# A two-layer hybrid decoder step on Trainium2: gate steps earlier, early head loads, the last tile's norms moved, and fewer look-ups

## The chip, the core and the metric

The kernel runs on one core of one Trainium2 chip. The metric is the device time of one execution, in microseconds; TensorE, VectorE (DVE), ScalarE (ACT), GpSimd (POOL) and SyncE (SP) are the core's engines, and SP issues nearly all transfers.

## What is computed

One inference step of a two-layer trunk for two groups: a prompt of 1024 tokens and 8 samples of one new token with 4096 cached keys. Per layer, one projection feeds four mixers (retention, mLSTM, gated delta rule, sparse attention), then follow the output projection and a feed-forward network. All is fp32.

```python
h = rmsnorm(x);  z = h @ w_in[l]                 # columns split among the heads
o_ret = retention(rope(q), rope(k)/8, v, S)      # S = S*g + k v^T
o_ml  = mlstm(q, k/8, v, i, f, C, n, m)          # log-space gates, C = g*C + w k v^T
o_g   = gated_delta(l2(q), l2(k), v, decay, beta, S)  # after a causal conv of width 4
o_n   = nsa(q, gates, kv, cache, ..., rel_bias)  # _t5_bias(rel_bias, distance)
y = concat(headnorm(o_ret)*silu(g), headnorm(sig(o)*o_ml), headnorm(o_g)*silu(g), o_n)
x = x + rmsnorm(y @ w_out[l]);  x = x + rmsnorm(convffn(rmsnorm(x)))
# _t5_bias: bucket 31 holds every distance of 1024 and more
```

## The kernel before

Each layer runs six stages one after another: project_in, recurrent_prompt, recurrent_sample, nsa_prompt, nsa_sample, dense. A stage is a block in which every engine has its own written list of instructions; the engines meet by semaphores, and the next stage begins when all engines are through and the stage's transfers have landed.

**project_in** (line 470) computes z in 8 column chunks (order CHUNKS) of nine row tiles, eight of the prompt and one of the samples. A step n = 9 i + t takes some 5 us on TensorE; the weights are split into a high and a low part (`zi_whi`, `zi_wlo`), and three products per part pair are summed. ScalarE or VectorE puts a tile out into one of NZO = 8 buffers `zi_z`, and SP stores it to z in memory at its step (line 667); the rotation reuses a buffer NZO steps later. Between the steps lie the causal convolution (POOL, stored by `conv_store`) and the gate steps. The table GATES says at which n each engine does which gate step: SP's "load" reads gate columns back from z, VectorE makes logarithms (L427) and a running maximum ("scan", L443), TensorE sums and turns them (L368 to L382). In layer 0 the stage starts with the look-up of position biases, `look_up_sample` (L699): a one-hot table times the bias table, for 32 groups of 128 cached keys, then the rest (L702).

**recurrent_prompt** (line 2447) runs 8 tiles of 128 tokens through the three recurrences, in a software pipeline. SP issues (prompt_sync, line 1768) heads of tile 0, tables, rows, heads of tile 1, values_in(0), rows_in(1), gains, values_in(1), and then `beside`, some 80 loads for the sample, before it enters the tile loop, whose first act is the heads of tile 2. TensorE and VectorE wait for a tile's heads (`heads_in`), tables (`tables_in`) and rows. A tile ends with squares on ScalarE (`head_sums`, L2057), a power on POOL (L1865), twelve scalings on ScalarE (L2092), a multiply with the gains on VectorE (`gained`, L2299), and SP's store to y_mix (L1843). Behind the loop VectorE scales the final states (L2438 to L2444).

**recurrent_sample** (line 2586) does one step of the three recurrences for 32 rows (8 samples x 4 heads). A state lies as 128 partitions x 16 rows x 64 columns. VectorE multiplies a state by a selected vector (`dot`, L2669) and reduces over the 16 rows (L2670) to `part`; TensorE's `collect` (L2625) sums groups of partitions. Between these, TensorE turns the prompt's keys for the next stage (`prompt_turns_pe`, L2797, L2801) and computes the compressed keys (L2808). Its callbacks `past`, `innovation`, `first_output`, `outputs` stand at places in the sequence of turns. **nsa_prompt** stores what the stages before left.

Of the kernel before, what the change touches and what calls it, by code (L numbers as in the profile page):

```python
# [15 lines left out]
F32 = mybir.dt.float32  # L16
# [7 lines left out]
P = 128  # L24
# [88 lines left out]
def program(nc, io):  # L113
    with ExitStack() as ctx:
# [30 lines left out]
        for l in range(DEPTH):  # L145
            env["gates"] = KeptGates(nc, l)
# [139 lines left out]
class FirstRows:  # L286


    def __init__(self, nc, ctx, conv, turned, high, low, out):
# [4 lines left out]
        self.seen = (high("fr_seen0", [33, 2048]), low("fr_seen1", [33, 2048]))  # L294
# [17 lines left out]
KEPT_AT = 226016  # L312

# [9 lines left out]

class GateTiles:


    def __init__(self, at, skip, kept, ones):
        self.kept, self.qa, self.ones = kept, kept.qa, ones
        self.gates = at("g_in", [P, 16], skip=skip)
# [140 lines left out]
def project_in(kit, env, io, l, h_hi, h_lo):  # L470
# [6 lines left out]
    NBK, NZO, PART = 7, 8, 4  # L477
# [37 lines left out]
    with ExitStack() as c:  # L515
# [6 lines left out]
        raw_at = Place(nc, nc.sbuf_base, l)  # L522
# [9 lines left out]
        zo = sb("zi_z", [P, NZO, ZC])  # L532
        x_at = Place(nc, nc.sbuf_base, l)
# [7 lines left out]
        Q = GateTiles(raw_at, 4 * PART * ZC, env["gates"], tabs.ones)  # L541
# [7 lines left out]
        with nc.Block(no_gpsimd_drain=True) as b:  # L549
            @b.sync  # L550
            def _(sp):
# [28 lines left out]
                if FIRST:  # L580
# [10 lines left out]
                    for T in range(2):  # L591
                        seen(F.seen[T][:], io["c_onehot_dec"][:, 2048 * T:2048 * T + 2048])
# [55 lines left out]
                for i in range(NZ):  # L648
                    for t in range(TT):
# [19 lines left out]
                        if n - 2 in conv_scale:  # L669
                            conv_store(conv_scale[n - 2])  # L670
                        if n in conv_in:
                            conv_loads(conv_in[n])
                        if n in GATES["sp"]:
                            if GATES["sp"][n] == "load":
                                sp.wait_ge(S("lo_ready"), PART * 14)
                                for k in range(NZO):
                                    sp.wait_ge(S(f"z_stored{k}"), 16 * len(range(k, 4 * TT, NZO)))
                            gates_sync(kit, env, io, l, Q, sp, GATES["sp"][n])
                        if i + 2 < NZ and t == 5:
# [5 lines left out]
                sp.wait_ge(S("rows_stored"), 32)  # L685

            @b.tensor
            def _(pe):
# [163 lines left out]
            def _(dve):  # L852
# [71 lines left out]
                def sample_tables():  # L924
                    dve.wait_ge(S("sample_looked_up"), 1)
                    link(V.tensor_copy(tabs.slc[:].rearrange("p j h -> p (j h)"), ps[:, 4, 0:32 * H]))
# [61 lines left out]
                if FIRST:  # L988
                    page_rows()
# [739 lines left out]

class PromptTiles:  # L1730


    def __init__(self, nc, ctx, states, kept):
        def sb(name, *shape):
            return ctx.enter_context(nc.sbuf_tensor("r_" + name, [P, *shape], F32, allow_name_mangling=True))
        self.Sret, self.Caug, self.Sgdn, self.mprev = states.Sret, states.Caug, states.Sgdn, states.mprev
        self.zq, self.vr, self.vm, self.gz = sb("zq", 2, 4, 256), sb("vr", 2, 256), sb("vm", 2, H, HD + 1), sb("gz", 2, 3, 256)
        self.xq = sb("xq", 2, 8, HD)
        self.rope = sb("rope", NT, HD)
        self.upper, self.maskT = sb("upper", P), sb("maskT", P)  # L1740
        self.lev, self.lev0T, self.xi = sb("lev", STEPS + 1, P), sb("lev0T", P), sb("xi", 3, H)
        self.gains = sb("gains", 3, 256)
        self.kept, self.qa, self.fq, self.fk = kept, kept.qa, kept.fq, kept.fk
        self.brow = sb("brow", 2, 2, H, P)
        self.ta, self.tb, self.qk = sb("ta", 8, HD), sb("tb", 8, HD), sb("qk", 2, 8, HD)
        self.sqj = sb("sqj", 12, HD)
# [6 lines left out]
        self.den, self.th, self.smo, self.gain = sb("den", 2, H), sb("th", 3, 256), sb("smo", H, HD), sb("gain", 2, 3, 256)  # L1753
# [2069 lines left out]
```

## Time and profile before

| | us |
|---|---|
| three runs | 4074.05, 4089.0, 4096.01; median 4089.0 |
| the profiled run | 4070.88, its span 4069.1 |
| granted TensorE clock, mean of the span | 0.946 of full speed |
| recurrent_prompt, layer 0, from the page's timeline | 419.93 to 684.65 |
| recurrent_sample, layer 0 | 684.65 to 719.94 |

A row of the timeline gives the start, the duration, the engine, the line, the operation with its tiles and shapes, and in brackets the idle time of the engine before it with what ended that. "PEld" is TensorE's load of a stationary operand; "SPq" is SP issuing a transfer. An fp32 matmul shows up as two pieces.

### The profile page before, as it was taken

To read this page: it belongs to the slowest core of one execution; us is meant where nothing else is said; L and a number is where in the kernel's file an instruction comes from. 1 tells how busy PE (TensorE), PEld (TensorE's weight loads), DVE (VectorE), ACT (ScalarE), POOL (GpSimd) and SP (SyncE) were. 2 spreads that over 40 slices of the span, in tenths; PEclk is the share of its full clock that TensorE was granted. 3 is DMA by queue.
4 is the path that set the end of the run, shared out by engine and by line. 5 is a ranking of instruction groups with operands and counts; after the bars stand their busy time and mean duration, and the time that the engine had idled before them with its cause. 6 is when DMAs were issued, how large, how long until landed. Compare 5 with 4: busy or idle time off the path is not lost. (4 is left out here: it accounts for less than half of the span.)

```text
span 4069.1 us, 55149 instructions
## 1 busy us (share of the span) xinstructions
PE 3674.9 (90%) x22004; PEld 3149.9 (77%) x22004; DVE 1938.8 (48%) x3751; ACT 1259.3 (31%) x2863; POOL 411.7 (10%) x288
## 2 busy tenths in 40 slices
PE   8999796779899999999979988958797999999998
PEld 7888686446578999987668877844465799999875
DVE  4235587554354333335532456866444443333455
ACT  3111364442232212134431114635322321211333
POOL 0054001002110000000001540010120100000000
PEclk9999898799999999999989998978898999999999
DMA  4443333225242222265453433331343322222653
GB/s 135 156 158 121 115 100 97 58 80 226 99 150 65 79 63 78 64 221 191 160 174 108 159 118 115 93 100 45 133 181 118 132 70 63 79 63 77 225 183 131
DMA packets 302618, 486.49 MB, mean 120 GB/s; under 512 B 66818, under 2 KB 228642, under 8 KB 297806
## 3 DMA queue, kind: packets, MB, share of 16 engines
q1 hardware_dynamic: 297754, 415.85, 32.2%
q0 software_dynamic: 4608, 67.11, 4.1%
q8 instruction: 175, 2.87, 0.3%
q14 instruction: 81, 0.66, 0.1%
HBM read 386.39 MB, written 107.61 MB: 121 GB/s over the span
## 5 line engine op out<-in xcount | busy, mean ns | idle before, releaser
L1338 PE MATMUL ps<-h_hi,fu_hi 128*128 128x344 f32 x2112 | 682.9, 323 | 11.5 <-DVE h_lo L1562 7.3
L1340 PE MATMUL ps<-h_hi,fu_lo 128*128 128x344 f32 x2112 | 678.4, 321 | 0.0
L1339 PE MATMUL ps<-h_lo,fu_hi 128*128 128x344 f32 x2112 | 678.1, 321 | 0.0
L735 PE MATMUL ps<-zi_whi,h_hi 128*128 128x468 f32 (+1 forms) x1152 | 439.4, 381 | 15.5 <-DVE zi_wlo L866 12.7
L1338 PEld LDWEIGHTS ps<-h_hi,fu_hi 128*128 128x128 f32 x2112 | 398.5, 189 | 15.6 <-DVE h_lo L1562 7.8
L1340 PEld LDWEIGHTS ps<-h_hi,fu_lo 128*128 128x128 f32 x2112 | 399.3, 189 | 0.0
L1339 PEld LDWEIGHTS ps<-h_lo,fu_hi 128*128 128x128 f32 x2112 | 398.5, 189 | 0.0
L739 PE MATMUL ps<-zi_wlo,h_hi 128*128 128x468 f32 (+1 forms) x1024 | 388.4, 379 | 0.0
L740 PE MATMUL ps<-zi_whi,h_lo 128*128 128x468 f32 (+1 forms) x1024 | 388.1, 379 | 0.0
L1364 PE MATMUL ps<-fd_whi,fd_fhi 128*128 128x512 f32 x704 | 277.6, 394 | 15.0 <-DVE fd_flo L1579 14.2
L1366 PE MATMUL ps<-fd_whi,fd_flo 128*128 128x512 f32 x704 | 276.1, 392 | 0.0
L1365 PE MATMUL ps<-fd_wlo,fd_fhi 128*128 128x512 f32 x704 | 275.6, 391 | 0.0
L735 PEld LDWEIGHTS ps<-zi_whi,h_hi 128*128 128x128 f32 x1152 | 220.6, 191 | 45.9 <-DVE h_lo L862 13.0
L740 PEld LDWEIGHTS ps<-zi_whi,h_lo 128*128 128x128 f32 x1024 | 195.9, 191 | 25.8
L739 PEld LDWEIGHTS ps<-zi_wlo,h_hi 128*128 128x128 f32 x1024 | 196.3, 192 | 24.8
L1573 DVE TENSOR_TENSOR fd_wlo<-w_ahead,fd_whi 128x1024 fp32r<-128x1024 f32 x88 | 107.8, 1225 | 177.7 <-ACT fd_whi L1427 177.7
L1652 DVE TENSOR_TENSOR fu_f<-fu_c,ps 128x344 f32<-128x344 f32 x132 | 67.2, 513 | 238.7 <-PE ps L1340 186.3
L1640 DVE TENSOR_SCALAR fu_c<-fu_g,fu_side 128x1024 f32<-128x1024 f32 x44 | 33.1, 753 | 301.6 <-ACT fu_g L1472 301.5
L866 DVE TENSOR_TENSOR zi_wlo<-zi_raw,zi_whi 128x468 fp32r<-128x468 f32 (+1 forms) x128 | 94.3, 744 | 165.5 <-ACT zi_whi L796 164.6
L1364 PEld LDWEIGHTS ps<-fd_whi,fd_fhi 128*128 128x128 f32 x704 | 133.0, 189 | 51.3 <-DVE fd_wlo L1573 18.6
L806 ACT ACTIVATE zi_z<-ps 128x468 f32<-128x468 f32 (+1 forms) x64 | 35.8, 559 | 427.9 <-PE ps L740 427.6
L1472 ACT ACTIVATE fu_g<-ps 128x344 f32<-128x344 f32 x132 | 60.1, 457 | 348.5 <-PE ps L1340 348.5
(624 smaller groups left out, 6810.6 us busy)
## 6 DMA issues: line engine op xcount, KB each, us to landing
w_ahead<-w_ffn_down SPq DMA_DIRECT2D x44, 1024.0 KB, 5.9
z<-zi_z SPq DMA_DIRECT2D x112, 234.0 KB
zi_h<-z SPq DMA_DIRECT2D x64, 384.0 KB, 4.7
f_all<-fu_f SPq DMA_DIRECT2D x44, 516.0 KB, 3.4
w_ahead<-w_ffn_gate SPq DMA_DIRECT2D x44, 512.0 KB, 4.8
w_ahead<-w_ffn_up SPq DMA_DIRECT2D x44, 512.0 KB, 6.0
fd_raw<-w_ffn_down SPq DMA_DIRECT2D x22, 1024.0 KB, 5.7
zi_raw<-w_in SPq DMA_DIRECT2D x24, 936.0 KB, 5.5
```

Of the source, the lines that this page charges most:

```text
L735: nc.tensor.matmul(out, rows_hi, w_hi[i % 2][:, k, c0], start=(k == 0), stop=False)
L739: nc.tensor.matmul(out, rows_hi, w_lo[i % 2][:, k, c0], start=False, stop=False)
L740: m = nc.tensor.matmul(out, rows_lo, w_hi[i % 2][:, k, c0], start=False, stop=(k == KD - 1))
L866: V.tensor_tensor(w_lo[i % 2][:, k, 0:span(i)], raw[:, part(i, k), 0:span(i)], w_hi[i % 2][:, k, 0:span(i)].bitcast(F32), ALU.subtract).th ...
L1338: nc.tensor.matmul(out, up_hi[f % 2][:, j, k, :], h_hi[:, k, seg], start=(k == 0), stop=False)
L1339: nc.tensor.matmul(out, up_hi[f % 2][:, j, k, :], h_lo[:, k, seg], start=False, stop=False)
L1340: m = nc.tensor.matmul(out, up_lo[f % 2][:, j, k, :], h_hi[:, k, seg], start=False, stop=(k == KD - 1))
L1364: nc.tensor.matmul(out, hi, w_hi[:, q, part], start=(f == 0), stop=False)
L1365: nc.tensor.matmul(out, hi, w_lo[:, q, part], start=False, stop=False)
L1366: m = nc.tensor.matmul(out, lo, w_hi[:, q, part], start=False, stop=(f == NF - 1))
L1573: V.tensor_tensor(w_lo[:, q], raw(pp)[:, f % 2], w_hi[:, q].bitcast(F32), ALU.subtract).then_inc(S("w_low"), 1)
L1652: V.tensor_tensor(fo[:, f % 4, seg], cv[:, f % 2, seg], ps[:, bank(f, 1, s), 0:SEG], ALU.mult).then_inc(S("up_read"), 1)
```

## The change

1. `look_up_sample`: one matmul for the 16 groups of the farther 2048 keys, copied 16 times by VectorE; 16 matmuls for the nearer ones.
2. project_in: the gate steps stand earlier; output buffers fall from 8 to 5, and the gates' tiles get their room; `conv_store` stands before the step's z store; at steps 66 and 70 SP issues 16 loads for recurrent_prompt (heads of tiles 0 and 1, tables, rows), into room of the raw weights.
3. recurrent_prompt: these loads are gone from it, and TensorE and VectorE don't wait for heads, tables or rows in tiles 0 and 1. The last tile's sums of squares (two of its three groups), power, scalings, gains, state scalings and store leave the stage.
4. recurrent_sample: takes these in; `dot` becomes `chosen`, one multiply of the selected vector with the partition map, after which TensorE sums 16 accumulating products with the state; the order on VectorE and TensorE is new. nsa_prompt issues the last y store.

```diff
-    NBK, NZO, PART = 7, 8, 4
+    NBK, NZO, PART = 7, 5, 4
-    GATES = {"sp": {54: "load", 65: "decay", 70: "max"}, "pe": {58: "sums", 61: "rows", 63: "max", 65: "ends", 68: "mu"},
-             "act": {55: "softplus", 60: "exps", 67: "shifts"},
-             "dve": {55: "start", 56: "logs", 59: "cols", 62: "scan", 64: "max", 66: "shifts", 69: "rows"}}
+    GATES = {"sp": {38: "load", 58: "decay", 68: "max"}, "pe": {47: "sums", 52: "rows", 57: "max", 61: "ends", 65: "mu"},
+             "act": {42: "softplus", 52: "exps", 65: "shifts"},
+             "dve": {41: "start", 45: "logs", 50: "cols", 55: "scan", 60: "max", 62: "shifts", 66: "rows"}}
+    HEADS_AT, ROWS_AT = 66, 70
...
+                        if n - 2 in conv_scale:
+                            conv_store(conv_scale[n - 2])
                         z_wait(sp, n)
...
-                        if n - 2 in conv_scale:
-                            conv_store(conv_scale[n - 2])
...
+                        if n == HEADS_AT:
...
+                            early.load_heads(kit, env, io, sp)
+                        if n == ROWS_AT:
+                            sp.wait_ge(S("rows_stored"), 32)
+                            early.load_rows(kit, env, sp)
...
-                    for j in range(32):
-                        nc.tensor.matmul(ps[:, 4, j * H:j * H + H], F.seen[j // 16][:, j % 16:j % 16 + 16 * 127 + 1:16], F.rel[:], start=True, stop=True)
+                    nc.tensor.matmul(ps[:, 4, 0:H], F.far[:], F.rel[:], start=True, stop=True)
+                    for j in range(16, 32):
+                        nc.tensor.matmul(ps[:, 4, j * H:j * H + H], F.seen[:, j - 16:j - 16 + 16 * 127 + 1:16], F.rel[:], start=True, stop=True)
...
+    def load_heads(self, kit, env, io, sp):
...
+        for t in range(2):
...
+            ld(self.xq[:, t].rearrange("p h d -> p (h d)"), env["g_conv"][t * P:t * P + P, 0:512])
+            ld(self.zq[:, t, 0:2].rearrange("p a n -> p (a n)"), z[r0:r0 + P, RQ:RQ + 512])
+            ld(self.zq[:, t, 2:4].rearrange("p a n -> p (a n)"), z[r0:r0 + P, MQ:MQ + 512])
...
-    heads_in(0)
-    ldc = Loads(sp, S("tables_in"))
...
-    heads_in(1)
     values_in(0)
-    rows_in(1)
...
-        if t:
+        if 1 <= t < NT:
             sp.wait_ge(S("y_ready"), t)
...
-        if t == NT:
-            gained(p)
...
-                def collect(i, bank):
-                    pe.wait_ge(S("repT"), 1)
-                    nc.tensor.matmul(ps[0:R, bank, 0:HD], repT[:], part[:, i], start=True, stop=True).then_inc(S("collected"), 1)
+                def collect(i, st):
+                    for d in range(16):
+                        m = nc.tensor.matmul(ps[0:R, 7, i * HD:i * HD + HD], wsel[:, i, d, :], st[:, d, :], start=(d == 0), stop=(d == 15))
+                    m.then_inc(S("collected"), 1)
...
-                prompt_turns_pe(kit, env, pd, pe, {3: past, 6: innovation, 12: first_output, -1: lambda: None, -2: outputs})
+                prompt_turns_pe(kit, env, pd, pe, {4: past, 8: innovation, 12: second_output, -1: third_output, -2: lambda: None})
...
+                pool.wait_ge(S("last_sums"), 1)
+                nc.gpsimd.tensor_tensor(last.r12[:, 1], last.ss12[:, 1], mhalf[:, 0:12], ALU.pow).then_inc(S("last_r"), 1)
...
+                def last_scaled():
+                    act.wait_ge(S("last_r"), 1)
+                    for j in range(3 * H):
...
-                def dot(i, q, st, done):
-                    link(V.tensor_tensor(tmp[:], st[:], sel[:, q].unsqueeze(2).to_broadcast([P, 16, HD]), ALU.mult))
-                    link(V.tensor_reduce(part[:, i], tmp[:].rearrange("p d e -> p e d"), AX.X, ALU.add), S(done))
+                def chosen(i, q, done):
+                    link(V.tensor_tensor(wsel[:, i], sel[:, q].unsqueeze(2).to_broadcast([P, 16, R]),
+                                         repT[:].unsqueeze(1).to_broadcast([P, 16, R]), ALU.mult), S(done))
```

In `prompt_turns_pe` place -1 lies before the compress product (L2808) and -2 behind it.

## Rows read from the trace of the kernel before

**Rows 1.** The page, part 1: busy time, share of the span, instructions of each engine.

```profile
PE 3674.9 (90%) x22004; PEld 3149.9 (77%) x22004; DVE 1938.8 (48%) x3751; ACT 1259.3 (31%) x2863; POOL 411.7 (10%) x288
```

**Rows 2.** Busy time by stretch: us, each engine's busy time, PEclk, DMA share, GB/s.

```profile
684.70:718.30 33.60, 22.40 (x137) 19.30 (x137) 29.12 (x43) 8.27 (x16) 4.40 (x2) 0.75 0.54 135
44.00:88.00 44.00, 44.00 (x224) 38.42 (x225) 26.72 (x40) 17.56 (x27) 3.65 (x6) 0.95 0.34 105
```

**Rows 3.** Timeline (start, us, engine, line, operation), PE, the look-up.

```profile
28.32 14.03 PE L699 MATMUL ps<-fr_rel,fr_seen 33*128 33x4 f32 x64
```

**Rows 4.** Busy time by stretch, four column chunks, then the two with gates.

```profile
133.62:310.08 176.46, 176.46 (x833) 156.33 (x832) 57.02 (x84) 27.71 (x52) 58.99 (x31) 1.00 0.49 162
310.08:361.15 51.07, 48.10 (x215) 42.16 (x214) 28.17 (x49) 11.05 (x20) 24.59 (x14) 0.93 0.43 137
361.15:410.91 49.76, 46.48 (x213) 40.58 (x212) 32.09 (x65) 4.23 (x7) 23.33 (x13) 0.97 0.25 87
```

**Rows 5.** Groups by line on PE in 320:410: busy, mean ns, idle before.

```profile
L368 PE MATMUL ps<-g_qa,g_upper 128*128 128x64 f32 x2 | 0.7, 449 | 3.0 <-DVE g_qa L427 3.0
L376 PE MATMUL ps<-ident,g_scan 32*128 32x32 f32 x1 | 0.2, 243 | 2.3 <-DVE g_scan L443 2.3
```

**Rows 6.** One line's instructions (L443, ns min/median/max); then the timeline at 657.

```profile
L443 DVE TENSOR_TENSOR g_scan<-g_scan x14: 278/280/1895, 366.5 to 2389.0; 32x128 f32<-32x128 f32 x14
...
657.26 2.27 POOL L1865 TENSOR_TENSOR r_r<-r_ss,mhalf 128x12 f32<-128x12 f32 x1 [25.79 <-DVE r_ss L2432]
659.14 0.16 DVE L2321 TENSOR_TENSOR r_den<-r_den,g_qa 128x4 f32<-128x4 f32 x1
```

**Rows 7.** Timeline, the start of recurrent_prompt.

```profile
421.40 0.31 POOL L1859 MEMSET r_G<- 128x256 f32 x1
...
424.31 1.11 PE L1879 MATMUL ps<-ident,r_xq 128*128 128x128 f32 x4 [10.08 <-DMA r_zq<-z]
...
428.24 0.74 SPq L80 DMA_DIRECT2D r_vr<-z  x1
...
432.12 0.69 DVE L2339 TENSOR_TENSOR r_ta<-r_zq,r_rope 128x512 f32<-128x512 f32 x1 [11.64 <-DMA r_xi<-c_xi]
```

**Rows 8.** Timeline, the heads of tile 2 on SP and PE.

```profile
470.83 0.33 SPq L80 DMA_DIRECT2D r_xq<-g_conv  x1
...
478.30 1.12 PE L1879 MATMUL ps<-ident,r_xq 128*128 128x128 f32 x4 [5.26 <-DMA r_zq<-z]
```

**Rows 9.** Timeline, the end of recurrent_prompt.

```profile
670.43 10.76 SPq L1843 DMA_DIRECT2D y_mix<-r_y  x2
...
674.48 2.28 POOL L1865 TENSOR_TENSOR r_r<-r_ss,mhalf 128x12 f32<-128x12 f32 x1 [14.31 <-DVE r_ss L2432]
...
680.86 0.33 SPq L1843 DMA_DIRECT2D y_mix<-r_y  x1
...
684.65 3.51 POOL L2652 MEMSET c_wb<- 128x4096 f32 x1 [7.89 <-POOLq L110]
```

**Rows 10.** Timeline of recurrent_sample: DVE, then PE's compress product.

```profile
688.09 0.69 DVE L2677 TENSOR_TENSOR d_own<-d_every,d_dqm 128x512 f32<-128x512 f32 x1
...
690.66 1.23 DVE L2669 TENSOR_TENSOR d_tmp<-d_st,d_sel 128x1024 f32<-128x1024 f32 x1
691.92 1.86 DVE L2670 TENSOR_REDUCE d_part<-d_tmp 128x64 f32<-128x1024 f32 x1
...
702.79 7.41 PE L2808 MATMUL ps<-p_cT,c_wb 128*128 128x65 f32 x64
```

**Rows 11.** Timeline, the nearest rows to the new sums.

```profile
954.27 3.49 PEld L3370 LDWEIGHTS ps<-e_pages,e_ss 128*4 128x4 f32 x62
...
486.07 0.67 PE L1967 MATMUL ps<-r_rvp,r_XT 64*64 64x64 f32 x8
```

**Rows 12.** Timeline, a z tile put out on DVE and stored by SP.

```profile
325.70 0.64 DVE L881 COPY zi_z<-ps 128x468 f32<-128x468 f32 x1
...
330.75 0.50 SPq L667 DMA_DIRECT2D z<-zi_z  x1
```

More of the change, by code:

```diff
@@ L293, in __init__ @@
         self.xn = turned("fr_xn", [P, 2, D])
-        self.seen = (high("fr_seen0", [33, 2048]), low("fr_seen1", [33, 2048]))
+        self.far, self.seen = high("fr_far", [33, P]), low("fr_seen", [33, 2048])
         self.rest = out("fr_rest", [33, NDEC - PAST], skip=ZC * 4)
@@ L521, in project_in @@
         sq = sb("zi_sq", [P, 8, HD])[:]
-        raw_at = Place(nc, nc.sbuf_base, l)
+        early = env["early"]
+        assert early.at == nc.sbuf_base and early.end <= early.at + 4 * ZC * (3 * PART + KD)
         raw = sb("zi_raw", [P, 3 * PART, ZC])
@@ L590, in _ @@
                     seen = Loads(sp, S("seen_in"))
-                    for T in range(2):
-                        seen(F.seen[T][:], io["c_onehot_dec"][:, 2048 * T:2048 * T + 2048])
+                    seen(F.far[:], io["c_onehot_dec"][:, 0:P])
+                    seen(F.seen[:], io["c_onehot_dec"][:, 2048:PAST])
                     seen(F.rest[:], io["c_onehot_dec"][:, PAST:NDEC])
@@ L987, in _ @@
                         chunk(i, t)
[L988 to L989 removed]
+                        if FIRST and i * TT + t == NZ * TT - 2:
+                            page_rows()
         kit.clear()
@@ L1727, in turn_number, with __init__, sb, store @@
     return 4 * t + 1 + "gmrx".index(kind)
+LAST_AT = 200000
+class LastTile:
+    def __init__(self, nc, ctx, l):
+        at = Place(nc, LAST_AT, l)
+        def sb(name, *shape):
+            return at("r_" + name, [P, *shape])
+        self.y = ctx.enter_context(nc.sbuf_tensor("r_y", [P, 2, 12, HD], F32, allow_name_mangling=True))
+        self.o3, self.gain = sb("o3", 2, 3, H, HD), sb("gain", 2, 3, 256)
+        self.ss12, self.r12, self.sqj, self.den = sb("ss12", 2, 12), sb("r12", 2, 12), sb("sqj", 12, HD), sb("den", 2, H)
+        self.decay = sb("decay", H)
+    def store(self, kit, env, sp):
+        st = Loads(sp, kit.sem("last_stored"))
+        st(env["y_mix"][SEQ - P:SEQ, 0:768], self.y[:, 1].rearrange("p a n -> p (a n)"))
+        return st
@@ L1730, with __init__ @@
 class PromptTiles:
-    def __init__(self, nc, ctx, states, kept):
+    def __init__(self, nc, ctx, states, kept, early, last):
         def sb(name, *shape):
+            if nc.sbuf_base < early.end and nc.sbuf_base + 4 * math.prod(shape) + 32 > early.at:
+                ctx.enter_context(nc.sbuf_tensor("r_gap", [P, (early.end - nc.sbuf_base) // 4], F32, allow_name_mangling=True))
             return ctx.enter_context(nc.sbuf_tensor("r_" + name, [P, *shape], F32, allow_name_mangling=True))
         self.Sret, self.Caug, self.Sgdn, self.mprev = states.Sret, states.Caug, states.Sgdn, states.mprev
[L1737 to L1741, printed above, removed]
+        self.xq, self.zq, self.brow = early.xq, early.zq, early.brow
+        self.rope, self.upper, self.maskT, self.lev, self.lev0T, self.xi = early.rope, early.upper, early.maskT, early.lev, early.lev0T, early.xi
+        self.vr, self.vm, self.gz = sb("vr", 2, 256), sb("vm", 2, H, HD + 1), sb("gz", 2, 3, 256)
@@ L2149, in prompt_scalar @@
             m.then_inc(S("w_g"), 1)
-        if post:
+        if post and p < NT - 1:
             act.wait_ge(S("m_o"), p + 1)
@@ L2166, in prompt_scalar @@
             m.then_inc(S("mi"), 1)
-        if post:
+        if post and p < NT - 1:
             act.wait_ge(S("g_o"), p + 1)
@@ L2583, in store, with recurrent_sample @@
         return st
-def recurrent_sample(kit, env, io, l, data, pd):
+def recurrent_sample(kit, env, io, l, data, pd, last, states):
     nc, S, ps, ident, mhalf, kept = kit.nc, kit.sem, env["ps"], env["ident"], env["mhalf"], env["kept"]
@@ L2831, in prompt_turns_act @@
             g += 1
+    beside()
     act.wait_ge(S("p_ld2"), 16 * 10)
@@ L2856, in prompt_keys_dve, with nsa_prompt @@
     link(V.tensor_scalar(pd.kc[:, 0:NC], ps[:, 4, 0:NC], pd.peadd[:, 0:1], None, ALU.add), S("kc"))
-def nsa_prompt(kit, env, io, l, pd, data, states):
+def nsa_prompt(kit, env, io, l, pd, data, states, last):
     nc, S, ps, ident, y_mix = kit.nc, kit.sem, env["ps"], env["ident"], env["y_mix"]
@@ L3726, in mixers @@
         zq = c.enter_context(kit.nc.sbuf_tensor("p_zq", [P, NT, 320], F32, allow_name_mangling=True))
-        recurrent_prompt(kit, env, io, l, states, data, zk, zq)
+        last = LastTile(kit.nc, c, l)
+        recurrent_prompt(kit, env, io, l, states, data, zk, zq, last)
         kit.next_stage()
@@ L3731, in mixers @@
         pd = PromptData(kit.nc, c, wb, peadd, zk, zq)
-        recurrent_sample(kit, env, io, l, data, pd)
+        recurrent_sample(kit, env, io, l, data, pd, last, states)
         kit.next_stage()
-        nsa_prompt(kit, env, io, l, pd, data, states)
+        nsa_prompt(kit, env, io, l, pd, data, states, last)
         kit.next_stage()
```

158 lines of the change are left out of this document (96 added, 62 removed).

## The prediction

> **What bounds the kernel now.** The page comes first: TensorE is busy for 90% of the span [rows 1], so a change pays only where TensorE waits, or where it does work that can go. The chain of waits lies wholly in the last dense stage, which the change leaves alone, so it is no help. I went on to busy time by stretch. In project_in after the look-ups TensorE works without a gap (44.00 of 44.00 us), whereas in recurrent_sample it works for 22.40 of 33.60 us and VectorE for 29.12 [rows 2]: the first is bound by TensorE, the second by VectorE. Then came the timeline at each stage edge, for who starts last and what it waited for. The layers repeat each other, so one row of two stands, and I give layer 1's sum beside it.
>
> **1. The look-up, layer 0 only.** 32 fp32 matmuls make 64 pieces in 14.03 us, 0.219 each [rows 3]. The change keeps 1 + 16, so 15 x 2 x 0.219 = 6.6 us go. Behind them TensorE is full [rows 2], so nothing there absorbs the gain, unless the first weights arrive late; bounds 3 to 6.6, I take 6.6. One copy more on VectorE (a 128x64 broadcast) lies beside TensorE's work: 0.
>
> **2. The gate steps.** Four column chunks (nine tile steps each, some 5 us a step) without gates take 176.46 us, 44.11 each at full clock; the two that hold the gate steps take 51.07 and 49.76 [rows 4]. The excess is 6.96 + 5.65 = 12.6 us (layer 1: 12.2). Its rows are waits for VectorE, 3.0 and 2.3 us [rows 5], and a clock that falls to 0.93 and 0.97 over these chunks [rows 4]. The change loads the gates at step 38 instead of 54 and leaves more steps between hand-overs: from the load to the logarithms 7 instead of 2, from the scan to TensorE's turn of it 2 instead of 1; only the last of TensorE's waits for VectorE, the ends one step behind the maximum, keeps its distance. I expect the first two waits to go and the clock to stay up. TensorE's own gate matmuls, some 1.1 us a layer, stay, and so may half a microsecond at the ends. Gain 11.0 + 10.6 = 21.6; bounds 0 (every hand-over late again) to 24.8.
> The scan's 7 small operations normally take 0.28 us each but reached 1.895 [rows 6]; the moved scan may again lie beside GpSimd's convolution. Two steps, some 10 us, hide seven of them even at a mean of 1.2.
>
> **3. The start of recurrent_prompt.** TensorE begins at 424.31 after 10.08 us of waiting, and VectorE at 432.12 after 11.64, on the last of the stage's table loads; GpSimd's clears end at 421.7 [rows 7]. With tables and the first two tiles loaded inside project_in, VectorE can start at 421.75, 10.4 us earlier (layer 1: 9.9). That is not all kept. SP's queue still holds values_in(0), which starts at 428.24 and moves to 421.74, and then some 80 sample loads, and only behind them the heads of tile 2, issued at 470.83; for these TensorE already waits 5.26 us [rows 8]. So what is gained at the front is handed back there, except by what SP's queue itself advances: 428.24 - 421.74 = 6.5, and two row issues fewer, 0.9, makes 7.4 (layer 1: 7.0). A longer wait there may drop the clock; I take off 1 us for each layer. Gain 6.4 + 6.0 = 12.4; bounds 8 to 20 (10.4 + 9.9).
> The moved loads are 16 issues on SP at steps 66 and 70 of project_in, between stores; each is 0.4 to 0.7 us, 6 to 10 us in all, which the output buffers must bridge (rival D).
>
> **4. The tail of recurrent_prompt.** The store of the last tile but one is issued at 670.43. Then come squares, GpSimd's power from 674.48 for 2.28, the scalings, the gain, the last store at 680.86, and the next stage starts 3.79 us behind that, at 684.65 [rows 9]. All of it from the squares on leaves the stage, and the end is now the earlier store plus the same 3.79: 674.2. VectorE's and ScalarE's own rests (the sample's columns, up to some 672.5) stay below that. Gain 684.65 - 674.2 = 10.4, twice 20.8; bounds 18 to 21.
>
> **5. recurrent_sample.** VectorE sets its length: its work runs from the stage's start at 684.65 [rows 9] to 718.3 [rows 2], 33.7 us. It loses four products and reduces, 1.23 + 1.86 each [rows 10], and gets four multiplies of 128x512, at 0.69 as the one of that size there: 4 x (3.09 - 0.69) = 9.6 us less on VectorE. Then it waits for TensorE, which gets four sums of 16 accumulating fp32 matmuls, 32 pieces each, in place of one matmul. No row has this shape. Bounds: 62 loads of 4 columns in 3.49 us (0.056 a piece, 1.8 us a sum), and the 64 pieces of the compress product in 7.41 (0.116, 3.7 us) [rows 10, 11]; eight 64x64 pieces took 0.67 [rows 11], some 0.07 with the run-out, and with 32 columns the case is nearest to these: I take 2.0 us a sum. TensorE's new order from the stage's start: first sum 6.75 to 8.75, turns to 11, second sum to 13.3, turns to 15.5, third to 17.5, turns to 18.6, and the fourth, which VectorE's chain of products of 1.23 us and multiplies of 0.69 makes ready at 17.2, to 20.6. The last stands ahead of the compress product now, so that starts at 20.6 instead of 18.1 and ends at 28.0. With the key bias and the value turn behind it the stage's VectorE ends near 30 instead of 33.7. Gain 3.6 a layer, 7.2 in all; at 1.8 a sum 8.4, at 3.7 a loss of 3 a layer (each further microsecond of a sum counts four times on TensorE); the sign turns at about 2.9.
> The last tile's twelve scalings lie on ScalarE and its power on GpSimd, between the turns' copies; ScalarE is busy 8.27 of 33.60 us [rows 2] and has room for them. The gain product and the decays go to VectorE in its wait for TensorE: 0. The last y store goes into nsa_prompt beside other stores: 0.
> A rule that speaks against this: two-input operations of VectorE beside GpSimd's power ran at their normal price, 0.16 us at 659.14 inside the power that runs from 657.26 for 2.27, though the scan at 1.895 shows that a long GpSimd operation can hold VectorE up [rows 6]. The Trainium skill, SBUF — State Buffer, "SBUF: two separate sides", says that a VectorE operation with two SBUF inputs and a GpSimd operation that reads SBUF keep each other out for a whole instruction. By that the outer product beside the moved power would wait up to 2.28 us in each layer and the sum would be 4 us smaller (rival E).
>
> **The sum.** 6.6 + 21.6 + 12.4 + 20.8 + 7.2 = 68.6 us. The profiled run took 4070.88 us (its span 4069.1), so 4002.3 on it; but it lies 18 us below the median of the three runs, 4089.0, and against that the sum gives 4020.4.
>
> **Rivals.** A (0.15): the queue behind the sample loads lets TensorE catch up, or the clock costs nothing, so the starts give their 20 us: 4013. B (0.18): a sum costs 3.7 us, as recurrent_sample runs partly at half clock (its granted clock is 0.75 [rows 2]): 68.6 - 2 x (3.6 + 3) = 55 us, 4034. C (0.12): the gates are late again at their new place (the loads at step 38 come beside the convolution's, the evictions before them on VectorE): half of 21.6 is lost, 4031. D (0.04), the slower side: output buffers fall from 8 to 5. SP already comes late to a store: a tile whose copy out begins at 325.70 is sent off at 330.75 [rows 12]. With five buffers a tile's buffer must be free 5 x 5.07 = 25 us later. Once a store lands later than that, eviction, then TensorE, stalls in each of 144 tiles, and a stall of more than 68.6 / 144 = 0.48 us a tile eats the whole gain; at 1 us a tile the time is 4164. Against it: 5 us late and some 2 us of flight are far from 25. E (0.05): the ports keep VectorE out as said above: 4024. F (0.04), the change doesn't do what it says: the starts still wait at `cleared` and the heads give nothing, 56 us, 4033. The forecast has 0.42.
>
> **How the numbers follow.** Runs vary by 22 us, so the median can lie 10 us off by itself. The likeliest is 4020. B with C gives 68.6 - 13 - 11 = 44.6, 4044; A with sums at 1.8 us gives 4012, and a median as low as the profiled run stood takes off up to 18 more, 3994. The range is 3988 to 4048. A measurement tells about 0.5% from no change, 20 us: a time under 4068.6 is faster. Of the rivals only D and a meeting of B, C and F come near it. Faster 0.90, same 0.06, slower 0.04.
>
> **What would show it.** The look-up with 34 pieces in 7.4 us; chunks of 44 to 45 us throughout project_in, no wait of TensorE for a gate tile; VectorE's first operation of recurrent_prompt about 2 us behind the stage's start, but a wait of 8 us instead of 5.3 for the heads of tile 2; 3.8 us from the store of tile 6 to the next stage; recurrent_sample some 31.7 us long, the sums at 0.06 to 0.07 a piece. I am wrong if the sums exceed 3 us, if evictions wait for stores, or if a stage behind takes the gain back.

## The result and the profile after

| | before | after |
|---|---|---|
| median, us | 4089.7 | 4042.6 (4038.4 to 4043.1, 4 runs) |
| ratio | | 0.9892, 95% interval 0.9873 to 0.9911 |
| profiled run, its span | 4070.88, 4069.1 | 4042.56, 4040.8 |

The change is faster, by 47 us; the forecast was 69. The direction and the range hold (4042.6 in 3988 to 4048), the forecast gain is nearly half too large. Stage lengths from the timeline of three traces (each ends where the next stage's first clear or product starts):

| us | before L0 | after L0 | after again L0 | before L1 | after L1 | after again L1 |
|---|---|---|---|---|---|---|
| project_in | 419.9 | 412.4 | 412.1 | 373.3 | 370.6 | 371.7 |
| recurrent_prompt | 264.7 | 245.6 | 246.3 | 265.0 | 243.9 | 247.1 |
| recurrent_sample | 35.3 | 33.1 | 33.2 | 35.7 | 31.4 | 31.4 |
| nsa_prompt | 172.1 | 180.1 | 180.7 | 175.2 | 180.1 | 180.1 |
| nsa_sample | 224.6 | 233.8 | 233.8 | 228.1 | 230.0 | 230.5 |
| dense | 947.3 | 951.1 | 949.9 | 927.9 | 928.6 | 927.6 |

Between the first two traces the three changed stages lose 56.9 us and the three unchanged ones gain 28.6. So two questions are open: why 56.9 instead of 68.6, and what lengthens stages that the change doesn't touch.

**The look-up**, timeline of PE (after; this answers to [rows 3]):

```profile
30.16 0.38 PE L748 MATMUL ps<-fr_rel,fr_far 33*128 33x4 f32 x2
30.40 7.07 PE L750 MATMUL ps<-fr_rel,fr_seen 33*128 33x4 f32 x32
```

64 pieces in 14.03 became 34 in 7.31 (30.16 to 37.47), as forecast.

**The column chunks**, busy time by stretch as in [rows 2] and [rows 4]; these chunks start with steps 36, 45, 54 and 63, and TensorE's gate steps lie in the last three:

```profile
220.38:264.52 44.14, 44.14 (x209) 39.06 (x208) 22.07 (x33) 8.42 (x16) 24.18 (x14) 1.00 0.59 188
264.52:314.27 49.75, 46.58 (x216) 40.78 (x215) 22.29 (x39) 9.74 (x17) 26.85 (x15) 0.97 0.47 157
314.27:359.02 44.75, 44.75 (x213) 39.35 (x211) 32.17 (x46) 7.66 (x14) 22.33 (x12) 1.00 0.43 148
359.02:403.10 44.08, 44.08 (x211) 39.11 (x209) 21.28 (x51) 4.02 (x7) 20.34 (x12) 1.00 0.45 148
```

The two long chunks (51.07 and 49.76) are gone; one of 49.75 has come, an earlier one (steps 45 to 53; the expectations below name it by step 44, the step just before it). The groups by line on PE in 220:412 say why (last: idle time before, with what ended it):

```profile
L786 PE MATMUL ps<-zi_whi,h_hi 128*128 128x468 f32 (+1 forms) x290 | 109.7, 378 | 3.2 <-DVE zi_wlo L917 3.2
...
L403 PE MATMUL ps<-g_qa,g_upper 128*128 128x64 f32 x2 | 0.3, 245 | 0.0
...
L411 PE MATMUL ps<-ident,g_scan 32*128 32x32 f32 x1 | 0.2, 247 | 0.0
```

The waits for gate tiles of [rows 5] are zero; in layer 1 one of 0.39 us for `g_scan` stayed. In their place stands one of 3.2 us for the split of the raw weights (`zi_wlo`), which no gate step touches. With 2.4 us more of TensorE's own time (46.58 for 44.14; the granted clock fell to 0.97) it makes up the 5.6 us of that chunk.

**The end of project_in.** Timeline of PE, SP and POOL, from the last product of the stage to the first work of the next:

```profile
402.31 1.87 SPq L356 DMA_DIRECT2D r_brow<-r_rows  x4
403.10 0.38 PE L788 MATMUL ps<-zi_wlo,h_hi 128*128 128x464 f32 x1
404.23 0.78 SPq L685 DMA_DIRECT2D g_conv<-zi_xc  x1
405.05 0.33 SPq L708 DMA_DIRECT2D z<-zi_z  x1
412.37 0.53 POOL L1918 MEMSET r_vm<- 128x520 f32 x1 [12.15 <-POOLq L110]
```

The stage ends 9.27 us behind that product; before it was 6.08 (layer 1: 9.94 and 6.08). The four row loads stand ahead of the last stores: 1 MB that must land too. The transfers issued in 402.2:411 landed so (DMA issues: KB each, median us from issue to landing):

```profile
r_brow<-r_rows SPq DMA_DIRECT2D x4, 256.0 KB, 5.6
g_conv<-zi_xc SPq DMA_DIRECT2D x1, 384.0 KB, 6.8
```

**recurrent_prompt**, start and end (timeline; these answer to [rows 7, 8, 9]):

```profile
414.26 0.69 DVE L2402 TENSOR_TENSOR r_ta<-r_zq,r_rope 128x512 f32<-128x512 f32 x1 [1.08 <-POOL r_G L1922]
453.29 0.33 SPq L80 DMA_DIRECT2D r_xq<-g_conv  x1
460.30 0.33 PE L1943 MATMUL ps<-ident,r_xq 128*128 128x128 f32 x1 [5.00 <-DMA r_zq<-z]
654.15 0.33 SPq L1906 DMA_DIRECT2D y_mix<-r_y  x1
657.94 3.51 POOL L2708 MEMSET c_wb<- 128x4096 f32 x1 [14.53 <-POOLq L110]
```

VectorE starts 1.9 us behind the stage's start (12.2 before). The heads of tile 2 are issued 40.9 us behind it instead of 50.9, and the wait for them is 5.00. In the second trace of the changed kernel it is longer:

```profile
460.35 1.11 PE L1943 MATMUL ps<-ident,r_xq 128*128 128x128 f32 x4 [9.11 <-DMA r_zq<-z]
```

The end of this wait, though, lies 47.9 and 48.3 us behind the stage's start in the two traces, where the two traces of the kernel before have 58.4 and 57.3 with waits of 5.26 and 8.99. The loads set its end; how long it is depends on when TensorE comes to it, in both kernels. From the store of tile 6 to the next stage it is 3.79.

**recurrent_sample** (timeline of PE, DVE and POOL; the sums stand where [rows 10, 11] gave the bounds):

```profile
664.70 3.62 PE L2681 MATMUL ps<-d_st,d_wsel 128*32 128x64 f32 x32 [0.74 <-DVE d_wsel L2737]
664.88 1.23 DVE L2733 TENSOR_TENSOR d_tmp<-d_sel,d_every 128x1024 f32<-128x1024 f32 x1
664.93 3.31 POOL L2710 TENSOR_TENSOR r_r<-r_ss,mhalf 128x12 f32<-128x12 f32 x1 [3.48 <-DVE r_ss L2752]
...
671.10 1.97 PE L2681 MATMUL ps<-d_st,d_wsel 128*32 128x64 f32 x32
```

A sum is 1.97 us (0.061 a piece); the first one of layer 0 took 3.62, at a granted clock of 0.50 (stretch 664.70 to 668.32), the lower level, 1.2 GHz. The clock had stood there from 646 on, with TensorE idle for 6.20 us at the stage's edge. The short wait just in front is not the reason: in layer 1 the first sum stands behind a wait too, and took 1.97 at a granted clock of 1.00.

```profile
2677.43 1.97 PE L2681 MATMUL ps<-d_st,d_wsel 128*32 128x64 f32 x32 [1.08 <-DVE d_wsel L2737]
```

VectorE's outer product, which began just ahead of GpSimd's power, kept its 1.23 us [rows 10]; the power took 3.31 instead of 2.28 [rows 9], and nobody waited for it.

**The unchanged stages.** Busy time by stretch, nsa_prompt of both layers, before and then after:

```profile
719.99:892.06 172.07, 143.08 (x764) 78.75 (x764) 102.34 (x317) 88.33 (x245) 0.00 (x0) 0.90 0.13 38
2737.89:2913.12 175.23, 144.37 (x764) 79.31 (x764) 102.35 (x317) 88.20 (x245) 0.00 (x1) 0.89 0.13 37
```

```profile
691.00:871.13 180.13, 151.80 (x764) 83.30 (x764) 102.36 (x317) 88.30 (x245) 0.00 (x1) 0.84 0.13 38
2702.10:2882.20 180.10, 150.33 (x764) 82.55 (x764) 102.35 (x317) 88.32 (x245) 0.00 (x0) 0.85 0.13 38
```

VectorE and ScalarE work as long as before, to 0.1 us; only TensorE is slower, by 6 to 9 us, at a granted clock of 0.84 for 0.90. What was lost there is clock.

### The profile page after: what moved, and what is told of

Its sections match the earlier page's. It is cut to its first block and busy times, and to the rows that moved or that the text cites. A ratio compares the mean times of both kernels' runs of the same rounds, so it can differ in the third digit from the quotient of the medians.

```text
span 4040.8 us, 55537 instructions
## 1 busy us (share of the span) xinstructions
PE 3699.9 (92%) x22214; PEld 3166.8 (78%) x22214; DVE 1930.3 (48%) x3746; ACT 1259.5 (31%) x2863; POOL 415.1 (10%) x288
## 3 DMA queue, kind: packets, MB, share of 16 engines
q8 instruction: 176, 2.88, 0.3%
## 5 line engine op out<-in xcount | busy, mean ns | idle before, releaser
L1692 DVE TENSOR_SCALAR fu_c<-fu_g,fu_side 128x1024 f32<-128x1024 f32 x44 | 33.2, 754 | 302.8 <-ACT fu_g L1524 302.7
```

## The experiments

Theory: the split of the weights is late because the convolution ahead of it on VectorE and GpSimd got later, and the row loads lengthen the stage's end. A disturbed chain has several links, so most runs move one of them. Ratios are against the kernel before, on the same chip.

### The changed kernel and the kernel before, once more

No edit. For the changed kernel:

> The changed kernel once more, as the measure for the next three and for a second trace. Theory: the stages behind recurrent_sample that the change leaves alone (nsa_prompt, nsa_sample, dense) took 22.7 + 5.9 us longer in its first profile than in the profile of the kernel before only because TensorE was granted less clock there (0.80 and 0.83 in two stretches of nsa_prompt of layer 0, against 0.91 and 1.00); then their lengths differ between two traces of the same code by several us too, with the clock. Rival: the change itself lengthens them (the last y store, the order of SP's stores); then nsa_prompt is again 180 us in both layers. Time 4042 by both.

Measured: 4041.2 us, ratio 0.9903 (0.9887 to 0.992); first long chunk 51.4 (layer 1: 50.0), the stage's other lengths in the table above. For the kernel before:

> The kernel before once more, for a second trace. Theory: the stages that the change leaves alone vary with the granted clock from one execution to the next; in the first trace of this kernel nsa_prompt and nsa_sample fell on a high clock (172.1 and 175.2, 224.6 and 228.1 us), and this one lies nearer to the 176 to 183 and 227 to 234 that four of the five traces with the change show. Rival: the change lengthens them; then the lengths of the first trace come again within 1 to 2 us.

Measured: one run, 4089.0 us; nsa_prompt 181.8 in layer 0, though 172.1 in its first trace, and the same 175.2 in layer 1. The gain and the new long chunk come back. The length of nsa_prompt isn't tied to the change in one trace: code that is the same takes 172 or 182. Against this second trace of the kernel before, the first one of the changed kernel loses 58.4 us in the three changed stages and gains 13.6 in the others, not 28.6; half of that difference was the first trace's.

### Where the gates begin

```diff
-             "dve": {41: "start", ...
+             "dve": {40: "start", ...
```

> VectorE's first gate step moves from step 41 to step 40, so that it lies ahead of GpSimd's convolution products and not beside them; nothing else. Theory: beside those products single operations of 0.19 us took 1.7 to 1.9, both engines were held, the convolution's tail came late, and the split of the next weights stood behind it on VectorE; TensorE waited 3.2 us and its clock fell. Then the column chunk of 49.75 us becomes about 45.5 (layer 1: 48.5 to 45), and the time falls by 7 to 8 us. Rival: the table that ScalarE loads for the softplus at step 42, and loads back for the convolution's tanh (1.28 us each), is what holds the chain: then no more than 1 us a layer goes.

Measured: 4039.4, ratio 0.9900 (0.9878 to 0.9923), 1.8 us below the changed kernel on the same chip, which is inside the spread of the runs (4030.0 to 4045.7). Chunks 51.4 and 46.8 instead of 51.4 and 50.0, and in layer 1 the next one grew to 51.2, by a new wait of 4.55 us for `g_scan`. VectorE's gate operations, though, have their short times again when they lie ahead of GpSimd's multiplies (timeline of DVE, first this run, then the changed kernel with the multiply beside it):

```profile
248.53 0.18 DVE L453 COPY g_qa<-g_zsm 128x32 f32<-128x32 f32 x1
249.03 0.18 DVE L455 TENSOR_SCALAR g_qa<-g_qa 128x32 f32<-128x32 f32 x1
```

```profile
253.77 8.25 POOL L816 TENSOR_TENSOR zi_h<-zi_h,zi_cw 128x768 f32<-128x768 f32 x4 [7.67 <-DMA zi_h<-z]
253.85 1.80 DVE L453 COPY g_qa<-g_zsm 128x32 f32<-128x32 f32 x1
255.97 1.72 DVE L455 TENSOR_SCALAR g_qa<-g_qa 128x32 f32<-128x32 f32 x1
```

0.18 became 1.8. That is a real cost of the place, but taking it away is not enough.

### The gates back where they were

The whole table GATES as before the change (see its diff); all else as changed.

> The changed kernel with the old places of all gate steps; buffers and early loads stay as changed. Theory: the move was worth the difference of the excess over 44.1 us of the chunks that hold gates, 12.6 to 6.3 us in layer 0 and 12.2 to 5.5 in layer 1: the time rises by 13 us. By the step of the prediction it would rise by 21.6. Rival: five buffers in place of eight make the old places dearer (a stalled store blocks an eviction): over 22 us, and chunks of over 51.1 us.

Measured: 4049.3, ratio 0.9928 (0.9912 to 0.9945), 8 us above the changed kernel. The chunk of steps 45 to 53 takes 48.1 (46.0) although no gate step is in it, and the two with gate steps 45.9 and 50.3 (45.6 and 49.8). So the gates' move is worth 8 us net, and the new wait isn't only theirs. One link is (timeline of ACT and PE; first this run, then the changed kernel):

```profile
266.14 0.85 ACT L863 ACTIVATE zi_xc<-zi_h 128x768 f32<-128x768 f32 x1 [9.65 <-DVE zi_h L938]
270.44 0.48 PE L786 MATMUL ps<-zi_whi,h_hi 128*128 128x468 f32 x1 [2.13 <-DVE zi_wlo L917]
```

```profile
265.89 0.96 DVE L938 TENSOR_TENSOR zi_h<-zi_h 128x768 f32<-128x768 f32 x1 [3.27 <-POOL zi_h L818]
266.92 1.28 ACT L863 ACT_TABLE_LOAD   x1 [7.38 <-issue]
268.21 0.85 ACT L863 ACTIVATE zi_xc<-zi_h 128x768 f32<-128x768 f32 x1
271.81 0.65 DVE L917 TENSOR_TENSOR zi_wlo<-zi_raw,zi_whi 128x468 fp32r<-128x468 f32 x1
272.51 0.48 PE L786 MATMUL ps<-zi_whi,h_hi 128*128 128x468 f32 x1 [3.17 <-DVE zi_wlo L917]
```

The softplus, now at step 42, takes ScalarE's table away from the convolution's tanh, which follows; the reload of 1.28 us stands between VectorE and the tanh, and the weight split behind the convolution on VectorE.

### The row loads one step earlier

```diff
-    HEADS_AT, ROWS_AT = 66, 70
+    HEADS_AT, ROWS_AT = 66, 69
```

> The four broadcast loads of the gate rows go from step 70 to step 69 of project_in. Theory: issued at 402.3 to 404.2, they (and the convolution's last store, queued behind their 1 MB) land last, so that the stage ends 9.3 us behind TensorE's last product (9.9 in layer 1) where it ended 6.1 behind it in the kernel before; then the distance falls to 6 to 6.5 and the time by about 7 us. Rival: the stage's end is set by the convolution's last store or the last z store by themselves, whatever is loaded: no change.

Measured: 4021.1, ratio 0.9854 (0.9837 to 0.987), 20 us below the changed kernel on the same chip. Timeline of SP and POOL:

```profile
396.41 1.88 SPq L356 DMA_DIRECT2D r_brow<-r_rows  x4
...
406.67 0.53 POOL L1918 MEMSET r_vm<- 128x520 f32 x1 [6.61 <-POOLq L110]
```

The stage ends 4.46 us (layer 1: 4.77) behind its last product, for 9.27 and 9.94. That is 10 of the 20 us. Against the first trace of the changed kernel (4042.56) this one (4028.64) loses 10.1 in the changed stages and 3.9 in the others; the last 6 us lie between the profiled runs and the medians, and no trace shows them.

### The convolution's store behind the step's store

```diff
-                        if n - 2 in conv_scale:
-                            conv_store(conv_scale[n - 2])
                         z_wait(sp, n)
...
+                        if n - 2 in conv_scale:
+                            conv_store(conv_scale[n - 2])
```

> The changed kernel with the convolution's store behind the step's z store again, as before the change; nothing else. The chunk that ends with step 44 is as long with the old gate places (48.1 us, layer 1 46.0) as with an earlier first gate step (51.4, 46.8), so neither the gates nor their place make it long. Theory: the store, issued some 5 us earlier, now flies with the next tile's loads of the convolution; GpSimd starts 1 to 2.6 us later relative to TensorE from the second tile on, and at step 44 its chain on VectorE holds the split of the next weights that TensorE waits for (3.2 us and a clock drop). Then this chunk falls from 49.8 to 51.4 to 44 to 45 us in layer 0 and from 48.5 to 50 to 44 to 45 in layer 1: 9 to 11 us. Rival: the five output buffers delay the evictions ahead of the chain; then nothing changes here.

Measured: 4038.5, ratio 0.9900 (0.9864 to 0.9937). The chunk stays long (49.7, 47.0): the place of this store is not what delays the split. By chance the run shows nsa_prompt at its shortest (busy time by stretch, layer 0):

```profile
693.86:863.99 170.13, 140.55 (x764) 76.99 (x764) 102.34 (x317) 88.24 (x245) 0.00 (x1) 0.91 0.14 41
```

Together with the earlier rows:

> The row loads at step 69 and the convolution's store behind the z store, together. Theory: both add up: 10 us at the end of project_in (the stage's end 4.5 us behind TensorE's last product was seen with the row loads at 69) and 9 to 11 in the chunk: 4041 - 20 = 4021 by the traces, or about 4011 if the 20 us that the row loads alone gave in time are kept. Rival: the last store, behind the last z store now, becomes the end of the stage and gives back up to 2 us a layer.

Measured: 4024.8, ratio 0.9879 (0.9836 to 0.9922); the end of the stage 5.82 (6.11) instead of 4.46 (4.77). The store's new place is worth 1.3 us a layer, at the stage's end.

### The heads of tile 2 ahead of the sample's loads

```diff
+    heads_in(2)
+    rows_in(2)
     beside(Loads(sp, env["kept"]))
     for t in range(NT + 1):
-        if t + 2 < NT:
+        if 1 <= t and t + 2 < NT:
```

> The changed kernel with the heads and rows of tile 2 issued ahead of the sample's 80 loads. Theory: SP's queue sets how much of the early start is kept; TensorE's wait for these heads (5.0 and 5.3 us, 9.1 in the second trace) goes, and with it a stretch at a clock of 0.78: recurrent_prompt gets 5 to 9 us shorter in each layer, 4041 - 10 to 18. Rival: SP now waits for tile 0 to free the buffers before it issues the sample's loads and the heads of tile 3, so that the wait moves to tile 3: no change, or some us lost.

Measured: 4016.5, ratio 0.9840 (0.9802 to 0.9877). Timeline of SP and PE:

```profile
421.30 0.32 SPq L80 DMA_DIRECT2D r_xq<-g_conv  x1
...
452.62 0.60 PE L1945 MATMUL ps<-ident,r_xq 128*128 128x128 f32 x4
```

Issued 11.3 us behind the stage's start instead of 40.9, and the wait is gone; recurrent_prompt takes 237.8 and 237.9 us instead of 245.6 and 243.9. The queue behind the sample's loads was the bound of that start, as the prediction had it.

### The old look-up, and fifteen small products

Queue 8 of the profile fetches instructions in pieces of 16 KB (2.88 MB in 176 pieces on the page, one for every 252 of TensorE's 44,428 instructions). Removing 30 pieces from the look-up moves all later fetches. The convolution's third tile is the one ahead of the late split. Where queue 8 stood during its load (DMA queues: packets, MB, share; the changed kernel, from the load's issue to the first multiply, then the run with the old look-up, likewise):

```profile
q1 hardware_dynamic: 1109, 2.36, 92.0%
q8 instruction: 1, 0.02, 0.8%
```

```profile
q1 hardware_dynamic: 1189, 2.21, 94.4%
```

All traces together bear this out. For the first three tiles of the convolution, both layers, 14 traces: with a fetch between issue and first multiply that took 7.03 to 9.59 us (54 loads, mean 8.0), without one 6.29 to 7.91 (30 loads, mean 7.0). No fetch falls there in the two traces of the kernel before and in the three runs below that shift the fetches; one falls on each of these loads in the other nine. A tile's load is also issued only when the tile before is through (`x_silu`), so late tiles make the next load late.

The old look-up in the changed kernel (32 matmuls, two tables):

> The changed kernel with the old look-up of 32 products; nothing else. In seven traces the loads of a convolution tile land 6.3 to 7.2 us after their first issue where no fetch of 16 KB of instructions (queue 8 of the profile) falls in between, and 7.1 to 9.6 where one does; before the change none falls on tiles 1 and 2, with the change one falls on tiles 0, 1 and 2 in both layers. Theory: it is TensorE's program that is fetched, in steps of 256 instructions, so that 60 instructions fewer ahead of them (30 pieces, each with its load) and 240 more in recurrent_sample shift the fetches onto these loads; then, with the 60 back, the fetches leave tiles 1 and 2, the chunk that ends with step 44 takes 44 to 45 us in both layers, and what the look-up costs (6 us) is about paid: 4038 to 4043. Rival: the late chain has another cause (buffers, addresses); then the chunks stay at 48 to 51 and the time rises by 6 us to 4047.

Measured: 4043.7 (six runs from 4037.7 to 4069.1), ratio 0.9922 (0.9897 to 0.9947). The fetch has left the tile, the load is issued as early as in the kernel before (67.8 in the table below) with the first multiply 7.5 us behind, and still the chunk takes 48.5 (48.3). Timeline of POOL and DVE in it:

```profile
266.37 1.88 POOL L817 TENSOR_TENSOR zi_h<-zi_h 128x768 f32<-128x768 f32 x1
266.58 1.70 DVE L457 TENSOR_SCALAR g_qa<-g_qa 128x32 f32<-128x32 f32 x1
...
269.44 0.95 DVE L937 TENSOR_TENSOR zi_h<-zi_h 128x768 f32<-128x768 f32 x1
```

GpSimd is through at 268.25, 11.9 us behind its first multiply, no slower than before. VectorE isn't ready: its gate operations, five of eight at 1.2 to 1.8 us beside GpSimd, then a split and an output tile stand ahead of its own addition, which starts 1.19 us late. Half of the theory holds. Fifteen small products instead, which move the fetches back without the old look-up:

```diff
                     turn(0)
+                    for j in range(15):
+                        nc.tensor.matmul(ps[0:H, 4, 200 + 4 * j:204 + 4 * j], F.rel[:], F.rel[:], start=True, stop=True)
                     turn(1)
```

> The changed kernel with 15 tiny products (4 x 4 over 33 rows, results unused) put into TensorE's wait of 3.6 us for the first rows of layer 0: 30 pieces, 60 instructions more, some 3 us of a wait. Theory: as above, the fetches leave the loads of tiles 1 and 2 in both layers, the chunk falls from 49.8 to 51.4 to 44 to 45 us and from 48.5 to 50 to 44 to 45: 4041 - 9 to 11. Rival: nothing but the products' own cost, 0 to 3 us more.

Measured: 4039.6, ratio 0.9888 (0.9869 to 0.9908); chunks 47.3 and then 48.7 (layer 1: 48.5, 45.7). Missed: in layer 0 the chunk keeps more than half of its excess over 44.1, in layer 1 all of it, and the next one gets a wait for `g_scan` (2.35 and 0.88).

The chain to the split in layer 0 / layer 1 of these runs, in us. The first and last column count from the end of the third chunk before the one that stalls (176.3 in the changed kernel); TensorE needs the split at 93.0. The fourth column runs from GpSimd's first multiply to VectorE's addition behind the convolution, the fifth from there to the tanh.

| run | third tile's load issued | to the first multiply | to VectorE's addition | to the tanh | split ends |
|---|---|---|---|---|---|
| before | 67.7 / 67.3 | 7.16 / 6.83 | 12.1 | 1.00 | 92.2 / 91.5 |
| after | 69.3 / 68.4 | 8.22 / 7.70 | 12.1 / 12.3 | 2.32 | 96.2 / 94.9 |
| gates back | 69.9 / 68.8 | 8.22 / 8.76 | 11.8 / 11.9 | 0.99 | 95.1 / 94.7 |
| start at 40 | 69.8 / 68.6 | 8.37 / 7.85 | 11.8 | 2.32 | 96.5 / 94.7 |
| old look-up | 67.8 / 67.6 | 7.47 / 7.53 | 13.1 | 2.31 | 94.9 / 94.8 |
| fifteen products | 68.1 / 68.4 | 7.61 / 7.41 | 13.1 / 12.6 | 2.31 | 95.3 / 94.9 |

The split had 0.8 to 1.5 us to spare. In the changed kernel two delays came, each about as large or larger: the load issued later and landing later (2.7 us together in layer 0, 2.0 in layer 1), and the table reload (1.3); in layer 0 they make up the 4.0 by which the split ends later. The runs that shift the fetches took most of the first away (with the old look-up 0.4 is left of 2.7, in layer 1 1.0 of 2.0), and a third came in its place, VectorE's own delay by the gate operations (1.0). No run was free of all three, and in each what was left was enough. A kernel without any of them was not tried, so that nothing else delays the split is not shown.

### Three changes together

The earlier rows, the early heads and the fifteen products in one kernel.

> The row loads at step 69, the heads of tile 2 ahead of the sample's loads, and the 15 products, together. Theory: they work at different places (the stage's end 10 us in the traces and 20 in time, recurrent_prompt 14 and 25, the chunk 9 to 11), so the time falls to between 4041 - 33 = 4008 and 4041 - 54 = 3987. Rival: what went in time beyond the traces (10 and 11 us) was a more favourable clock behind these stages, and isn't had twice: 4008 and no less.

Measured: 4007.0, ratio 0.9812 (0.9794 to 0.983), the lowest median here, though its interval meets that of the early heads alone (0.9802 to 0.9877). It is the rival's 4008: the gains of the single runs didn't add up in full. The chunks take 47.3 and 51.1 (46.3, 50.8): the second is new. Timeline of DVE, POOL and PE in it; then DVE's scan and POOL's multiplies in the changed kernel:

```profile
324.82 10.09 DVE L478 TENSOR_TENSOR g_scan<-g_scan 32x128 f32<-32x128 f32 x7
325.34 7.55 POOL L818 TENSOR_TENSOR zi_h<-zi_h,zi_cw 128x768 f32<-128x768 f32 x4 [3.86 <-DMA zi_h<-z]
334.96 0.31 PE L411 MATMUL ps<-ident,g_scan 32*128 32x32 f32 x1 [3.48 <-DVE g_scan L478]
```

```profile
326.65 6.99 DVE L478 TENSOR_TENSOR g_scan<-g_scan 32x128 f32<-32x128 f32 x7
327.82 7.59 POOL L816 TENSOR_TENSOR zi_h<-zi_h,zi_cw 128x768 f32<-128x768 f32 x4 [5.47 <-DMA zi_h<-z]
```

In the changed kernel the scan starts 1.2 us ahead of the multiplies, so that its first operations pass at their short price; with the first wait 1 us shorter it starts only 0.5 us ahead, takes 10.09 instead of 6.99, and TensorE waits for it 3.48. The wait for `g_scan` came in layer 1 with the start at 40, in both layers with the fifteen products and here; with the convolution's store moved back, layer 1 had a chunk of 47.0 and waited only 0.40 (0.39 in the changed kernel). So shortening the first wait often pays little before the second is moved too.

### Three output buffers

```diff
-    NBK, NZO, PART = 7, 5, 4
+    NBK, NZO, PART = 7, 3, 4
```

(The gate tiles get the two buffers' room besides.)

> The changed kernel with three output buffers in place of five, at the same place in memory otherwise. The prediction's slower rival had evictions wait for stores from the point at which a store lands later than the buffers last. Theory: stores leave SP up to 5.3 us late and land some 2 to 3 us behind, so three buffers (15 us) still bridge them: chunks without gates stay at 44.1 us, the chunk at step 44 at 48 to 51. Rival: three buffers are too few; chunks of 45 us and more everywhere, and over 50 us more in time.

Measured: one run, 4042.5 us; chunks without gates 44.1 as always. Even three buffers don't stall the tiles. How long a store of z is in flight no row shows.

## Why the prediction was right in direction and wrong in size

| step | forecast | measured in the traces | |
|---|---|---|---|
| 1 look-up | 6.6 | 6.7 in its pieces, 4.5 in this trace's stretch up to the end of the first chunk (90.8 to 86.3) | held |
| 2 gates | 21.6 | 13 (excess 12.6 to 6.3, 12.2 to 5.5) | failed |
| 2, 3 moved loads in project_in | 0 | 3.2 + 3.9 lost at the stage's end | failed |
| 3 start of recurrent_prompt | 12.4 | 8.7 + 10.5 | too small |
| 4 tail | 20.8 | 10.4 + 10.5 | held |
| 5 recurrent_sample | 7.2 | 2.2 + 4.2 | held in sum |

That the time came within the range, 5 us from its slow end, is in part luck: the start gave 6.8 us more than forecast, which nearly pays for the 7.1 that the moved loads took; what is left is mainly the 8.6 that the gates fell short. The terms measured in the traces add up to 57.

**The gates** are the step that failed: "I expect the first two waits to go and the clock to stay up". The waits went (but for 0.39 us in layer 1), but a new one of 3.17 (1.93) came at the weight split, and the clock of that chunk is 0.97. I had looked at who waits for the gates, not at what stands beside them at their new place. The table reload of 1.3 us is theirs; the larger delay, the convolution's loads 2.7 us late, is not: most of it goes when the instruction fetches are shifted, and the prediction had no term for it. It is about rival C's price (half of 21.6), by other links than it named. The scan's estimate, seven operations hidden "even at a mean of 1.2", held at 6.99 us, but only just; in layer 1 they took 8.68, a mean of 1.24, and TensorE waited 0.39; at 10.09 it doesn't hold.

**The moved loads** were costed as "16 issues on SP", and rival D asked only whether buffers bridge them. What counted was their landing at the stage's end, which the run with rows at 69 takes back.

**The start** gave nearly rival A's 20 us. The heads were 10.0 us earlier, not 7.4, as SP's remaining issues went faster too, and the falling clock that I took off did not come (granted clock 0.91 over the stage, 0.89 before). The forecast's named sign, a wait of 8 us, could tell nothing: in layer 0 the waits were 5.00 and 9.11 in two traces, 5.26 and 8.99 before, while their ends came 9 to 10 us earlier.

**recurrent_sample**: 2.0 us a sum was right for seven of eight sums; the first of layer 0, at a granted clock of 0.50, costs 3.6, rival B's price. Layer 0 gained 2.2 where layer 1 gained 4.2.

**Rival E** went the other way round: the product came first, so GpSimd paid, 1.03 us, at no cost to the end. The Trainium skill, SBUF — State Buffer, "SBUF: two separate sides", says that whichever of the two starts first keeps the other out; by that rule the order of the two rows (664.88, 664.93) decides, and the trace agrees: the power lost 1.03 of the 1.18 us that the product still ran. **Rivals D and F** fall with the runs above.

**What was given back.** 56.9 us in the changed stages became 47 in the time. Over the two traces of the kernel before and the twelve of kernels with the change, the three unchanged stages together are some 14 us longer with it. Their code is the same but for one y store that nsa_prompt now issues, and nsa_prompt's length follows the granted clock: over both layers of all 14 traces it runs from 170.1 us at 0.91 to 183.8 at 0.82. The kernel before, with 172.1 to 181.8, lies within that. That the change lowers the clock behind it is not shown; why it differs stays open. The prediction had no term for it, though "a stage behind takes the gain back" stood among its ways to be wrong.

## What to carry to other kernels

Before moving work off a waiting engine's path, list what lies beside its new place on each of the other engines, and the slack of whatever is queued behind it; here some 1 us of slack stood against delays of 1.3 and 2.7 us, and a third of 1 us came when one of them went. Of a load that moves, ask when it lands, above all ahead of the end of a stage that waits for all transfers. A wait that vanishes can uncover the next one, so price the second before counting the first.

## What the runs showed of the hardware

- One-input operations of VectorE (a copy and scalar operations on 128x32) took 1.7 to 1.8 us beside GpSimd's multiplies instead of 0.18; seven two-input ones of 32x128 took 10.09 beside them and 6.99 when they lay partly clear.
- A fetch of 16 KB of instructions stood among the tile's loads where they landed late: 8.22 us to the first multiply with it, 7.47 with the old look-up's order and without it. The Trainium skill, Runtime: NRT & Kernel Launch, "Instruction fetch mechanics", tells of such blocks of 256 instructions and calls the cost of crossing one mostly hidden. These rows agree with the size (252 instructions a piece), while a neighbour's load was 0.75 us later (1.0 in the mean of the 84 loads above); that difference has other parts than the fetch as well.
- ScalarE's return to the tanh table after a softplus took 1.28 us.
- The same fp32 sum of 32 pieces took 1.97 us at a granted clock of 1.00 and 3.62 at 0.50.
